# A hybrid decoder layer on 8 cores: earlier turns of the B groups, first weights on another DMA queue, zeros between the first dt steps

**Trace summary.** The page is one execution under the profiler, slowest core; times in us unless marked ns, Lnnn a source line. Parts: engine busy times, 40 slices in busy tenths (PEclk is TensorE's granted clock), DMA queues, the critical chain, the costliest instruction groups (busy, mean ns, idle before and its releaser), DMA issues.

```text
span 684.2 us, 12835 instructions; the slowest of 8 cores (677.8 to 684.2 us)
## 1 busy us (share of the span) xinstructions
PE 665.4 (97%) x5314; PEld 640.9 (94%) x5314; DVE 326.0 (48%) x528; ACT 324.9 (47%) x531; POOL 199.0 (29%) x309
## 2 busy tenths in 40 slices
PE   7999899999999999999999999999999999999995
PEld 6799789999899999999999999999999989999994
DVE  2447342135878777777777877764020130000003
ACT  3454603215787878798877778775200021110002
POOL 0035203413323444354344445354101102220000
PEclk9999999999999999999999999999999999999999
DMA  8742732325222221122322222139999959999910
GB/s 197 250 161 78 222 127 73 98 62 166 74 74 81 82 81 46 49 78 80 83 79 77 82 81 72 42 95 307 338 320 323 302 174 290 295 295 294 292 47 31
DMA packets 36121, 102.65 MB, mean 150 GB/s; under 512 B 4928, under 2 KB 12512, under 8 KB 36064
## 3 DMA queue, kind: packets, MB, share of 16 engines
q1 hardware_dynamic: 29344, 94.47, 44.9%
q0 software_dynamic: 2112, 5.27, 2.6%
q10 hardware_dynamic: 4608, 2.10, 1.1%
HBM read 98.83 MB, written 2.99 MB: 149 GB/s over the span
## 4 chain that ended last, share of the span: by engine, by line
PE 90%; DVE 3%; ACT 3%; DMA 2%; issue 1%; SPq 1%; another core or an unknown queue 0%; ACTq 0%
PE PS L714 29%; PE PS L390 13%; PE PS L391 12%; PE PS L392 12%; PE PS L419 6%; PE PS L425 5%; PE PS L645 4%; PE PS L612 2%; PE PS L629 2%; DMA work<-x 2%; ACT work L782 1%; DVE xs L1095 1%; PE PS L760 1%; PE PS L534 1%; PE PS L590 1%
## 5 line engine op out<-in xcount | busy, mean ns | idle before, releaser
L390 PE MATMUL PS<-xh,wh 128*128 128x342 f32 x552 | 182.8, 331 | 0.3 <-ACT raw L804 0.3
L391 PE MATMUL PS<-xl,wh 128*128 128x342 f32 x552 | 176.7, 320 | 0.0
L392 PE MATMUL PS<-xh,wl 128*128 128x342 f32 x552 | 176.1, 319 | 0.0
L782 ACT ACTIVATE work<-work 128x1024 f32<-128x1024 f32 (+4 forms) x83 | 75.2, 913 | 131.9 <-DVE work L1391 109.6
L390 PEld LDWEIGHTS PS<-xh,wh 128*128 128x128 f32 x552 | 104.4, 189 | 5.1 <-issue 3.7
L391 PEld LDWEIGHTS PS<-xl,wh 128*128 128x128 f32 x552 | 104.5, 189 | 0.0
L392 PEld LDWEIGHTS PS<-xh,wl 128*128 128x128 f32 x552 | 104.2, 189 | 0.0
L1095 DVE SCALAR_TENSOR_TENSOR xs<-raw,convp_sb,xs 128x1028 f32<-128x1028 f32 x60 | 82.6, 1376 | 2.6 <-ACT xs L782 1.0
L419 PE MATMUL PS<-xo,ring 128*128 128x129 f32 (+1 forms) x448 | 55.7, 281 | 0.0
L1410 DVE SCALAR_TENSOR_TENSOR work<-work,PS 128x129 f32<-128x129 f32 x8 | 2.3, 290 | 111.1 <-PE PS L714 111.1
L419 PEld LDWEIGHTS PS<-xo,ring 128*128 128x128 f32 x448 | 53.7, 196 | 0.4 <-issue 0.4
(11 more groups left out here) (214 smaller groups left out, 1125.3 us busy)
## 6 DMA issues: line engine op xcount, KB each, us to landing
ring<-w SPq DMA_DIRECT2D x92, 512.0 KB, 5.4
late<-w SPq DMA_DIRECT2D x72, 512.0 KB, 5.8
work<-x SPq DMA_DIRECT2D x4, 513.0 KB, 11.4
big<-x SPq DMA_DIRECT2D x4, 513.0 KB, 14.6
big<-cum_scr SPq DMA_DIRECT2D x16, 128.0 KB, 2.9
kT_v<-h ACTq DMA_DIRECT2D x16, 64.0 KB, 2.8
hl<-hlast POOLq DMA_DIRECT2D x16, 64.0 KB, 3.6
hd<-kT_v ACTq DMA_DIRECT2D x16, 64.0 KB, 3.0
```

What stands on the lines that cost most here:

```text
L390: mm(out, w_hi, hi, start=start, stop=False)
L391: mm(out, w_hi, lo, start=False, stop=False)
L392: return mm(out, w_lo, hi, start=False, stop=stop)
L782: return nc.scalar.activation(out, in_, f, **kw)
```

**Timings so far.**

- time, median of 3: 687.45 us (686.17 to 687.47)
- profiled execution: 685.96 us
- span of the slowest core (core 6): 684.2 us
- spans of the cores: 677.8 to 684.2 us
- TensorE busy: 665.4 us, 97%
- VectorE, ScalarE busy: 326.0 us, 324.9 us
- chain that ended last: TensorE 90%, VectorE 3%, ScalarE 3%, DMA 2%, issue 1%

**Computes.**

```python
proj = x @ w_in                                   # x: 1024 new tokens + 8 decode tokens, D_MODEL 1024
z, xbc, dt, q, k, v, gates = jnp.split(proj, IN_SPLITS, axis=-1)
# causal_dwconv: out = b + sum over 4 taps of xp[:, tap:tap+L] * w[tap]; then silu(out)
xbc, conv_state = causal_dwconv(xbc, conv_prev, conv_w, conv_b)
xs, bm, cm = jnp.split(xbc, [D_INNER, D_INNER + SSM_GROUPS * D_STATE], axis=-1)
dt = jax.nn.softplus(dt + dt_bias)
y, h_last = ssd_scan(xs_h, dt, a, bm, cm, h0)     # states: sum over tokens of B x decayed xs
...                                               # stick-breaking attention, gates, two layer norms, MLP
```

**Patch.** B group 1 starts two tiles of x later than B group 0 and not one, so `lag` is 1 and 3 steps behind dt's; its weights are split after x's third tile. The weights of dt and of B group 0 are fetched by ScalarE's DMA queue, and those of B group 1 by the same queue after ScalarE has cast x's first tile; SyncE's queue fetches x alone meanwhile. Behind each of the first two dt steps TensorE multiplies four tiles of zeros (`zeros(BRIDGE)`), into the bank that the zeros at the start use. The turns of B groups 0, 1 and 2 stand earlier in TensorE's order: at step 11 of group 2 and not 19, at step 6 of group 3 and not 12, and before the Q units and not behind the second. The first tap of group 1 on ScalarE stands ahead of a table load and two functions of dt, not behind them.

```diff
--- before.py
+++ after.py
@@ -91,7 +91,7 @@
 SETS = 2
 BLOCK = 256
 BLOCKS = SEQ // BLOCK
-WARM = 28
+WARM, BRIDGE = 28, 4
 MORE = (2 * KT * NT - (UPT + 2 * KT) * W) // (KT * 128)
 
 
@@ -345,11 +345,8 @@
                               cum_scr[2 * t:2 * t + 2].rearrange("h l -> (h l)").rearrange("(o n) -> o n", o=1)
                               .to_broadcast([128, 2 * OWN])).then_inc(s_cumr[t % 2], 16)
 
-            sp.dma_start(wdt, wdt_in).then_inc(s_w[0], 16)
             for k in range(KT):
                 sp.dma_start(xin[k], x_in[:, k, :]).then_inc(s_x[k], 16)
-                if k < 2:
-                    load(U_B + k)
             sp.dma_start(headp[:, :], headp_in).then_inc(s_par, 16)
             sp.dma_start(colp[:, :], colp_in).then_inc(s_par, 16)
             sp.dma_start(sbd[:, :], sbd_in).then_inc(s_par, 16)
@@ -445,19 +442,26 @@
                     op.then_inc(s_unit, 1)
 
             pe.wait_ge(s_init, 1)
-            for _ in range(WARM):
-                mm(PS[:, 7, 0:128], sqacc[:, 0:128], sqacc[:, 0:128], start=True, stop=True)
+            def zeros(count):
+
+                for _ in range(count):
+                    mm(PS[:, 7, 0:128], sqacc[:, 0:128], sqacc[:, 0:128], start=True, stop=True)
+
+            zeros(WARM)
             pe.wait_ge(s_w[0], 16)
-            for k in range(KT + 2):
+            for k in range(KT + 3):
                 if k < KT:
                     pe.wait_ge(s_x[k], 16)
                     step_of_dt(k)
+                    if k < 2:
+                        zeros(BRIDGE)
                 for n in range(2):
-                    if k == n + 1:
+                    lag = 1 + 2 * n
+                    if k == lag:
                         pe.wait_ge(s_wl, n + 1)
-                    if 0 <= k - 1 - n < KT:
-                        pe.wait_ge(s_xl, k - n)
-                        step_of_unit(U_B + n, 3 - 3 * n, k - 1 - n)
+                    if 0 <= k - lag < KT:
+                        pe.wait_ge(s_xl, k - lag + 1)
+                        step_of_unit(U_B + n, 3 - 3 * n, k - lag)
 
             def turn_b(j):
                 if j == 0:
@@ -468,26 +472,25 @@
                 turn_tokens(xs, 6).then_inc(s_btr, 1)
 
             def between_b2(i):
-                if i == 19:
+                if i == 11:
                     pe.wait_ge(s_dt, 1)
                     turn_b(0)
 
             def between_b3(i):
-                if i == 12:
+                if i == 6:
                     turn_b(1)
 
             pe.wait_ge(s_raw, 1)
             all_tokens(U_B + 2, 3, [between_b2])
             pe.wait_ge(s_raw, 2)
             all_tokens(U_B + 3, 0, [between_b3])
+            turn_b(2)
             pe.wait_ge(s_raw, 3)
             pe.wait_ge(s_xo, 16)
             for n in range(KT):
                 if n >= 3:
                     pe.wait_ge(s_qev, n - 2)
                 own_tokens(U_Q + n, PS[:, 3 + n % 3, 0:W])
-                if n == 1:
-                    turn_b(2)
                 if n == 2:
                     pe.wait_ge(s_btok, 3)
                     pe.wait_ge(s_dt, 12)
@@ -827,10 +830,17 @@
                 nc.scalar.copy(dst.rearrange("p (a b) -> p a b", a=3), PS[:, b0:b0 + 3, 0:NPIECE]).then_inc(s_kv, 1)
 
 
+            def load(u):
+                act.dma_start(tile_at(u).rearrange("p k n -> p (k n)"), w_in[u - 1]).then_inc(s_w[place[u]], 16)
+
+            act.dma_start(wdt, wdt_in).then_inc(s_w[0], 16)
+            load(U_B)
             for k in range(KT):
                 split_x(k)
-                if k < 2:
-                    split_w(U_B + k)
+                if k == 0:
+                    load(U_B + 1)
+                if k in (0, 2):
+                    split_w(U_B + k // 2)
             act.wait_ge(s_par, 48)
             fn(headp[:, 1:2], headp[:, 1:2], ACT.Exp).then_inc(s_dta, 1)
             split_w(U_B + 2)
@@ -845,13 +855,13 @@
             split_w(U_B + 3)
             conv_silu(0, bown[:, 0, :])
             keep_raw(1, 17, 0)
+            first_tap(1, 17)
             act.preload_act_table_set("natural_log_exp_and_others")
             act.wait_ge(s_dt, 2)
             fn(dtl, dtu, ACT.Ln).then_inc(s_dta, 1)
             act.wait_ge(s_dta, 4)
             act.wait_ge(s_dt, 3)
             fn(dtu, dtl, ACT.Exp, scale=-1.0).then_inc(s_dta, 1)
-            first_tap(1, 17)
             conv_silu(1, bown[:, 1, :])
             act.wait_ge(s_unit, U_B + 3)
             keep_raw(2, 18, 3)
```

**Predicted.** The prediction took TensorE to bound the kernel, so its idle gaps count: 4.0 of 5.07 us at the B groups plus 0.5 us at the start, 687.45 - 4.5 = 683.0 us, range 680.3 to 686.0.

**After the run.** Faster: a run takes 0.52% less time than it did.

The kernel takes 683.86 us (median; 682.18 us the fastest) against 686.69 us for the kernel before in the same comparison. The ratio is 0.9948, 95% interval 0.9932 to 0.9965: 0.52%, or 3.6 us. In two of the nine runs (727.35 and 746.04 us) one die ran at a lower clock; the ratios and the tables of the compared runs leave such runs out.

A forecast was written before the change was run, and what follows sets the result against it.

The forecast's parts named there:

- TensorE bounds, gaps count: Whole kernel: TensorE, busy 97% of the span and 90% of the chain, pays any idle time in front at the end.
- The chain of turns sets the waits: B groups: a turn frees `xs`, then first tap, three taps, silu; earlier turns should close the 1.09 and 2.33 us gaps.
- The size of that term: B groups' gaps: 1.09 plus 2.33 us of waits and 1.65 us of slow products, 5.07 us, of which 4.0 counted.
- The start: Start of the kernel, 2.71 us wait for x: new queue and zeros gain minus 1 to plus 2 us, likeliest 0.5.

**Why it came out 0.5% faster: the turns paid, the start did not.**

The forecast was 683.0 us, 4.5 us less than before, within 680.3 to 686.0; measured were 683.86 us, 3.6 us less by the ratio. In what follows the mean core is the mean span of all eight cores over the compared runs.

**Main cause.** In the kernel before, TensorE stood still 2.1 to 2.3 us on all eight cores ahead of the fourth turn, waiting for the last silu of the B groups, and 1.0 to 1.3 us on four cores for the copy of the third turned group. With only the three turns and the one first tap moved, and the start left as it was, the kernel ran at 0.9957 (0.9938 to 0.9976) of its time and the mean core gained 2.59 us; the whole change gave 0.9948 (0.9932 to 0.9965), with a mean core of 679.50 us against 679.48 with the turns alone. With only the start changed it ran at 0.9990 (0.9977 to 1.0004) and the mean core gained nothing.

**TensorE bounds, gaps count (right).** The prediction took every idle microsecond of TensorE as time of the kernel. Its busy time on the slowest core is 665.4 us in both kernels, and the span lost idle time. By the profiles the waits that the turns alone took away, less the new one, are 2.7 us on the mean of the cores, and the mean core gained 2.59 us.

**The chain of turns sets the waits (right for the kernel before; two misses met for the last silu).** The prediction moved the first taps by the steps that the turns move, put the last first tap near 70 us and the last silu near 79, and TensorE's arrival at its turn near 80. On the slowest core the tap began at 68.25 us, the silu ended at 78.97 us, and TensorE came at 78.77 us and waited 0.29 us. So tap to silu took 10.7 us and not the 9 us of the prediction: the last tap was done at 73.47 us, but ScalarE was held until 77.47 by the third Q unit's sums, two table loads and the decays. The silu was met at the forecast time because the tap came earlier than forecast, which is luck; turns placed still earlier were not tried, and by this order of ScalarE they would not bring this silu forward. Moving the third turn alone gave only half, 1.32 us on the mean core, with a new wait of 1.72 us for the third silu on every core: the earlier first two turns are needed.

**The size of that term (too large: the step that missed most).** The prediction added 1.09 us of wait for the third copy, 2.33 us for the fourth silu and 1.65 us of slow products behind it on the slowest core of the profile, 5.07 us, and counted 4.0 of it. With the turns alone it measured 2.6 us on the mean core, and 2.5 us (685.2 to 682.7) on the mean of the slowest ones. Three things made it smaller. The wait of about 1.1 us was on four cores and not on eight, those on which VectorE saw the end of the third turn 1.5 to 1.8 us late. The 1.65 us of slow clock after the gap was on two of eight. And a new wait came: K's weights can be fetched only when the fourth Q unit has freed their tile, and the DMA engines were full at 277 to 286 GB/s while the Q units asked for 280. TensorE waits up to 1.6 us for them: 0.42 us on the mean of the cores with the turns alone (three cores wait), 1.05 us with the whole change (seven), in one profile each. With half the weights of the last four Q units left unfetched that wait went from all eight cores. The prediction put this wait at nothing: it did not ask what the transfers behind the closed gap would do.

**The start (predicted plus 0.5 us within minus 1 to plus 2; 0.0 us on the mean core).** The prediction was right that a second queue brings no bandwidth (308 GB/s from 8 to 24 us on the slowest core before and after). It put the zeros at about 1 us, partly in idle time; they take 2.3 us of TensorE, in the place of waits for the most part, since where they are left out it waits 1.9 and not 0.9 us for group 0's weights on the mean of the cores, and 0.5 us more for x. Without them 5 of 8 cores fell to 1.2 GHz for a while at the start, and the ratio was 0.9956 (0.9933 to 0.9979), not to be told from the whole change's. It missed the cost of the late fetch: that of group 1's weights is issued at 7.5 us behind a cast that waits for x, and lands only at 18.4 us beside x's tiles, so that TensorE waits for it (1.52 us on the slowest core). With that one fetch issued ahead of the cast, that wait was gone from every core and the B groups ended 1.3 us sooner on the mean, in one profile from another chip; its ratio, 0.9934 (0.9905 to 0.9963), does not resolve a gain. What the start did bring is evenness: cores with a mean clock below 0.9935 fell from 37% to 10% with the start alone, and were 35% with the turns alone and 0% with both. It may be why the mean of the slowest cores is 681.7 us with the whole change and 682.7 us with the turns alone; but they ran in separate comparisons, and the intervals of the two ratios overlap, so that share is not shown. The two terms of the forecast, 4.0 and 0.5 us, measured 2.5 and about 0 us; that the total of 4.5 us came as near as 3.6 us lies in part in this evenness or in scatter, neither of which the forecast counted, and so in luck.

**What stays open.** Over three profiles each, the B groups end at 67.5 us with the old start (66.8, 68.1, 67.7) and at 66.7 us with the new one (66.8, 66.8, 66.6), yet the mean core is no faster. The stage behind it, from there to the first K product, is longer with the new start, 17.8 against 17.1 us beside the early turns, and 7 cores and not 3 wait there for the K weights. That need not be the start: with the new start and the early turns but no zeros it was 16.9 us, and with the early fetch 17.1 us, with three cores waiting in each. How much this wait changes from one execution to the next, and whether it hangs on the cores reaching their Q units together, was not tried.

**What to carry to other kernels.**

Where an engine turns or copies out of one buffer that a serial chain refills, the place of each such step in its order sets the pace of the whole chain; put it where its input has just become ready, look at what else the engines of the chain have to do in between, and move the earlier steps too, since the last one moved alone only meets its own input late. A gap on the bounding engine is also time in which transfers catch up: before counting a gap as gain, look at the DMA share and rate behind it and at what the next wait would be. And count a gap over all cores, since the slowest core of one profile shows the bad luck of that execution too.

**What the runs showed of the hardware.**

- A gap of 2.1 to 2.3 us on TensorE was followed by a fall to the lower level of the clock (1.2 GHz) on some cores and not on others: on 2 of 8 before, on 4 of 8 with the start alone. Where it happened, 32 products took 5.38 us and not 3.73. The same gap so costs 2.3 us or 4.0 us. Behind the shorter wait for K's weights the clock fell on one core after 1.32 us and stayed on three others after 1.44 to 1.59 us.
- Zeros between the first real steps kept the granted clock at 1.00 from 12 to 24 us on all eight cores of the profile of the whole change, where 5 of 8 fell to the lower level without them; in the time of the kernel no difference could be measured.
- In the kernel before, VectorE and ScalarE saw the end of the third turn at 74.26 and 74.32 us on core 6, 1.6 us behind its end by the profile (72.66); on core 0 they saw it at once (72.12 for 72.09). It was 1.5 to 1.8 us on cores 4 to 7, which made the wait of about 1.1 us there. With the turn ahead of the Q units the copy began at once on these cores too (66.69 for 66.66 on core 6). The cause was not found.
- On one chip, in the profiles of the kernel without zeros and of the one with the early fetch, the granted clock of all cores was 0.86 on the mean between 460 and 640 us and 0.81 from 640 to 660 us. The Trainium skill, TensorE: Matmul & The Clock Gate, section Seeing it yourself, tells of a limiter that takes a whole die to 13/16 of the clock (0.81), a third state beside the two levels. The trace of that stretch agrees with the 0.81. The profiles of the kernel before and after do not: in them the same stretch ran at 1.00 on all eight cores, with TensorE busy for 198 of 200 us on the slowest core after. Why they differ was not tried.
